# Weight pieces split one stage ahead, and a norm's root taken on four columns

## The diff under test

In `stage_attend`, after the last of its own pieces, the first four pieces of `wq` are loaded into the ring, ScalarE makes their high parts after its last copy of the attention's output, and GpSimd their low parts. Their tiles (`peer_high`, `peer_low`) lie where `bias`, `sc` and `work` of that stage lay. The last addition of squares is left out. TensorE sums the squares with 128 tokens on the partitions into one column for each of four groups of tokens; ScalarE takes the root of 128x4 values, with a root of one column ahead of it (`warm`), VectorE the reciprocal, and spreads the columns over an identity; one product with ones gives the factor in each partition. In `stage_peer` the scaling reads that product from PSUM, and root, reciprocal and the first four splits are gone; the subkeys are loaded first.

```diff
+def peer_source(m, g):
+    return m.weights[S_WQ + g // 4][:, (g % 4) * D:(g % 4 + 1) * D]
...
 def stage_attend(nc, m, h, final_gain, gain):
...
+            for g in (2, 3, 0, 1):
+                sp.wait_ge(lows, TILES - 4 + (g + 2) % 4 + 1)
+                sp.dma_start(raw[:, g, :], peer_source(m, g)).then_inc(m.peer_in[g], 16)
...
+            pool.wait_ge(turned, len(units))
+            for g in range(4):
+                pool.wait_ge(m.peer_highs, g + 1)
+                pool.tensor_tensor(m.peer_low[:, g, :], raw[:, g, :], m.peer_high[:, g, :].bitcast(F32),
+                                   ALU.subtract).then_inc(m.peer_lows, 1)
...
             pe.wait_ge(x_squared, 1)
-            pe.matmul(m.bank[5][:, :], m.ones, sq[:, 0, :], start=True, stop=True)
+            for t in range(TT):
+                for i in range(2):
+                    mm = pe.matmul(m.bank[4][:, t:t + 1], sq[:, i, t * P:(t + 1) * P], m.ones[:, 0:1], start=(i == 0), stop=(i == 1))
+            mm.then_inc(end_sums, 1)
+            pe.wait_ge(end_ready, 1)
+            pe.matmul(m.bank[5][:, :], m.ones, spread_of[:, :, :, :].rearrange("p a b n -> p (a b n)"), start=True, stop=True)
...
             outs_high(len(units) - 1)
+            for g in range(4):
+                act.wait_ge(m.peer_in[g], 16)
+                act.activation(m.peer_high[:, g, :], raw[:, g, :], ACT.Copy).then_inc(m.peer_highs, 1)
+            act.activation(warm[:, :], m.eps[:, :], ACT.Sqrt)
+            act.wait_ge(end_sums, 1)
+            act.activation(end_std[:, :], m.bank[4][:, 0:TT], ACT.Sqrt, bias=m.eps[:, :], scale=1.0 / D).then_inc(end_root, 1)
...
-                if j >= 1:
+                if 1 <= j < DC - 1:
                     chain(dve.tensor_tensor(sq[:, 0, :], sq[:, 0, :], sq[:, 1, :], ALU.add))
             dve.sem_inc(x_squared, 1)
+            dve.wait_ge(end_root, 1)
+            chain(dve.reciprocal(end_std[:, :], end_std[:, :]))
+            dve.tensor_tensor(end_spread, bcast(m.ident, 1, TT), bcast(end_std[:, :], 2, P), ALU.mult).then_inc(end_ready, 1)
 
 def stage_peer(nc, m, h, xT):
...
-            for g in range(CHUNKS):
-                if g >= RING:
-                    wait_low(sp, g - RING)
+            sp.dma_start(subkeys[:, :, :], d.subkeys).then_inc(keys_in, 16)
+            for g in range(RING, CHUNKS):
+                wait_low(sp, g - RING)
...
-            for g in range(BY_POOL):
+            for g in range(RING, BY_POOL):
...
-            act.activation(rstd[:, :], m.bank[5][:, :], ACT.Sqrt, bias=m.eps[:, :], scale=1.0 / D).then_inc(root, 1)
-            split(0)
-            split(1)
-            split(2)
-            split(3)
...
-            dve.wait_ge(root, norm + 1)
-            chain(dve.reciprocal(rstd[:, :], rstd[:, :]))
             for k in range(DC + 2):
                 if k < DC:
                     dve.scalar_tensor_tensor(out=work[:, k, :], in0=xT[:, k, :], scalar=m.vec[:, 4, k:k + 1],
-                                             in1=rstd[:, :], op0=ALU.mult, op1=ALU.mult).then_inc(scaled, 1)
+                                             in1=m.bank[5][:, :], op0=ALU.mult, op1=ALU.mult).then_inc(scaled, 1)
```

More of the change, by code:

```diff
@@ L1426, in stage_attend @@
         raw, raw_in = m.ring, m.ring_in
+        bias, sc = sb("bias", [P, H, BAND]), sb("sc", [P, H, BAND])
+        work = sb("work", [P, DC, T])
         high, low = sb("high", [P, SLOTS_AHEAD, D], F32R), sb("low", [P, SLOTS_AHEAD, D], F32R)
-        work = sb("work", [P, DC, T])
         qT, poolT = work[:, 0:4, :], work[:, 4:8, :]
@@ L1435, in stage_attend @@
         run, tail = m.run, sb("tail", [P, 16])
-        bias, sc, pT = sb("bias", [P, H, BAND]), sb("sc", [P, H, BAND]), sb("pT", [P, 2 * H, P])
+        pT = sb("pT", [P, 2 * H, P])
         less_max, es, den = (sb(v, [P, 2, H // 2]) for v in ("less_max", "es", "den"))
@@ L1444, in stage_attend @@
         first_outs = sb("first_outs", [P, 4, EARLY // 2 * P])
+        warm, end_std = sb("warm", [P, 1]), sb("end_std", [P, TT])
+        end_spread = spread_of[:, :, :, :].rearrange("p a b n -> p (a b) n")
         (highs, lows, done, squares, scaled, rounded, x_lows, q_squares, k_squared, q_sums, k_sums, q_root, k_root,
@@ L1454, in stage_attend @@
         rows_in = [m.sem(f"at_rows{i}") for i in range(TT)]
-        x_squared = m.sem("at_x_squared")
+        x_squared, end_sums, end_root, end_ready = (
+            m.sem(f"at_{x}") for x in ("x_squared", "end_sums", "end_root", "end_ready"))
+        m.peer_in = [m.sem(f"pe_raw{i}") for i in range(4)]
+        m.peer_highs, m.peer_lows = m.sem("pe_highs"), m.sem("pe_lows_pool")
         (mixed, added, summed, sums_sb, first_root, first_scaled, second_root, spread_ready, spread, final) = (
@@ L1936, in stage_peer @@
     iota = m.const[:, C_IOTA:C_IOTA + P]
-    squares, total, root, scaled = m.norm_sems
+    scaled = m.norm_sems[3]
     norm = m.norms
@@ L1953, in stage_peer @@
         raw = m.ring
-        high = sb("high", [P, RING, D], F32R)
-        low = sb("low", [P, RING, D], F32R)
+        high, low = m.peer_high, m.peer_low
+        sb("beneath", [P, 2, RING, D])
         with ExitStack() as part:
             pb = lambda name, shape, dt=F32: part.enter_context(nc.sbuf_tensor("pe_" + name, shape, dt))
-            work, rstd = pb("work", [P, DC, T]), pb("rstd", [P, T])
+            work = pb("work", [P, DC, T])
         with ExitStack() as part:
@@ L1995, in stage_peer @@
         coef_high, coef_low = [coef_high0[:, :, :], tail[0]], [coef_low0[:, :, :], tail[1]]
-        raw_in = [m.sem(f"pe_raw{i}") for i in range(RING)]
-        (highs, lows_pool, lows_dve, done, bank_free, rounded, h_lows, keys_in, q_ready, scored, score_sb, ranked, placed,
+        raw_in, highs, lows_pool = m.peer_in, m.peer_highs, m.peer_lows
+        (lows_dve, done, bank_free, rounded, h_lows, keys_in, q_ready, scored, score_sb, ranked, placed,
          exp_ready, exp_done, turned, turned_sb, row_mm, row_sb, hot_ready, gated, gates_mm, gates_sb, dots, acted,
@@ L2001, in stage_peer @@
             m.sem(f"pe_{x}") for x in (
-                "highs", "lows_pool", "lows_dve", "done", "bank_free", "rounded", "h_lows", "keys_in", "q_ready", "scored",
+                "lows_dve", "done", "bank_free", "rounded", "h_lows", "keys_in", "q_ready", "scored",
                 "score_sb", "ranked", "placed", "exp_ready", "exp_done", "turned", "turned_sb", "row_mm", "row_sb",
@@ L2022, in _ @@
         def _(sp):
-            for g in range(CHUNKS):
-                if g >= RING:
-                    wait_low(sp, g - RING)
+            sp.dma_start(subkeys[:, :, :], d.subkeys).then_inc(keys_in, 16)
+            for g in range(RING, CHUNKS):
+                wait_low(sp, g - RING)
                 if g < V0:
-                    src = m.weights[S_WQ + g // 4][:, (g % 4) * D:(g % 4 + 1) * D]
+                    src = peer_source(m, g)
                 else:
@@ L2031, in _ @@
                 sp.dma_start(raw[:, g % RING, :], src).then_inc(raw_in[g % RING], 16)
-                if g == RING - 1:
-                    sp.dma_start(subkeys[:, :, :], d.subkeys).then_inc(keys_in, 16)
             for k in range(DC):
@@ L2677, in program @@
         h = [keep("h_high", [P, DC, T], F32R), keep("h_low", [P, DC, T], F32R)]
+        with ExitStack() as beneath:
+            m.peer_low, m.peer_high = (beneath.enter_context(nc.sbuf_tensor(x, [P, 4, D], F32R)) for x in ("peer_low", "peer_high"))
         stage_attend(nc, m, h, m.vec[:, 2, :], m.vec[:, 3, :])
```

## The computation

```python
def rms_norm(x, g):
    xf = x.astype(jnp.float32)
    y = xf * lax.rsqrt(jnp.mean(xf * xf, axis=-1, keepdims=True) + EPS)
    return (y * g.astype(jnp.float32)).astype(x.dtype)

def peer(h, wq, subkeys, u_tab, v_tab):
    ...
    q = (ht @ wq).reshape(T, PEER_HEADS, 2, PEER_HALF)
    sc = jnp.einsum('thpd,hpnd->thpn', q, subkeys, preferred_element_type=jnp.float32)
    ...
```

## The kernel as it stood

| what | before |
|---|---|
| median of three runs | 2862.92 us (2860.42 to 2865.39) |
| profiled execution, its own time | 2866.79 us |
| span of its trace | 2865.0 us |
| TensorE busy | 2721.6 us, 95% of the span |
| VectorE busy | 2074.3 us, 72% |
| ScalarE busy | 1376.3 us, 48% |
| GpSimd busy | 955.3 us, 33% |

### Its profile

One profiled execution on the slowest core, in us unless ns is written; L12 is line 12 of the kernel. 1 busy time (PEld: TensorE's weight loads), 2 busy tenths in 40 slices (PEclk: granted clock), 3 DMA queues, 4 the chain that ended last, 5 costly groups with the idle time before them and its releaser, 6 DMA issues. The chain is left out here.

```text
span 2865.0 us, 35826 instructions
## 1 busy us (share of the span) xinstructions
PE 2721.6 (95%) x13903; PEld 2389.2 (83%) x13903; DVE 2074.3 (72%) x2776; ACT 1376.3 (48%) x1849; POOL 955.3 (33%) x496
## 2 busy tenths in 40 slices
PE   6999998896999999998888799999999999999999
PEld 3768876585888888874766689999999999999999
DVE  5466654466898888860564789998888778888884
ACT  3232124523777777750342334468787633333332
POOL 1425442141222222210220347623333334444430
PEclk9999999997999999999889899999999999999999
DMA  7327331114999999984310325579999999999993
GB/s 265 104 103 251 117 101 47 47 59 174 346 376 387 387 362 357 360 308 201 136 44 6 120 94 175 195 265 347 350 349 350 360 359 364 381 362 374 374 350 112
DMA packets 173996, 703.44 MB, mean 246 GB/s; under 512 B 24928, under 2 KB 52224, under 8 KB 140032
## 3 DMA queue, kind: packets, MB, share of 16 engines
q1 hardware_dynamic: 90432, 459.49, 43.9%
q0 software_dynamic: 47232, 142.66, 13.4%
q10 hardware_dynamic: 36160, 98.97, 9.3%
HBM read 657.50 MB, written 72.88 MB: 255 GB/s over the span
## 5 line engine op out<-in xcount | busy, mean ns | idle before, releaser
L134 PE MATMUL psum<-h_high,pe_high 128*128 128x384 f32 (+1 forms) x1664 | 570.7, 343 | 21.7 <-DVE h_low L2426 17.1
L135 PE MATMUL psum<-h_low,pe_high 128*128 128x384 f32 (+1 forms) x1664 | 564.5, 339 | 0.0
L136 PE MATMUL psum<-h_high,pe_low 128*128 128x384 f32 (+1 forms) x1664 | 564.5, 339 | 0.0
L2165 ACT ACTIVATE pe_high<-ring 128x1024 fp32r<-128x1024 f32 x272 | 287.2, 1056 | 329.5 <-PE psum L136 326.0
L2289 DVE TENSOR_TENSOR pe_low<-ring,pe_high 128x1024 fp32r<-128x1024 f32 x216 | 264.3, 1225 | 191.7 <-ACT pe_high L2165 189.0
L128 POOL TENSOR_TENSOR mx_slab_low<-mx_half_slab,mx_slab_high 128x1024 fp32r<-128x1024 f32 x88 | 226.5, 2576 | 410.6 <-ACT mx_slab_high L119 399.1
L134 PEld LDWEIGHTS psum<-h_high,pe_high 128*128 128x128 f32 x1664 | 313.7, 189 | 27.8 <-POOL pe_low L2043 17.9
L1362 DVE TENSOR_TENSOR slab_low_moe<-half_slab_moe,slab_high_moe 128x2048 fp32r<-128x2048 f32 x126 | 285.6, 2288 | 51.7 <-ACT slab_high_moe L1311 51.7
L136 PEld LDWEIGHTS psum<-h_high,pe_low 128*128 128x128 f32 x1664 | 313.2, 188 | 5.3
L135 PEld LDWEIGHTS psum<-h_low,pe_high 128*128 128x128 f32 x1664 | 313.7, 189 | 4.7
L2054 POOL DMA_INDIRECT pe_rows<-in_v_rows,pe_place x128 | 204.5, 1597 | 257.5 <-DVE pe_sums L2396 221.9
(11 more groups left out here) (458 smaller groups left out, 5925.7 us busy)
## 6 DMA issues: line engine op xcount, KB each, us to landing
half_slab_moe<-in_weights SPq DMA_DIRECT2D x128, 1024.0 KB, 7.5
ring<-in_weights SPq DMA_DIRECT2D x162, 512.0 KB, 5.6
hT<-in_weights SPq DMA_DIRECT2D x64, 1024.0 KB, 7.4
ring<-in_v_rows SPq DMA_DIRECT2D x128, 512.0 KB, 7.4
mx_half_slab<-in_weights SPq DMA_DIRECT2D x44, 1024.0 KB, 5.1
gates_rows<-pe_table ACTq DMA_DIRECT2D x12, 2048.0 KB, 10.8
pe_gt<-gates_rows ACTq DMA_DIRECT2D x16, 1536.0 KB, 22.9
gelu_rows<-pe_gl ACTq DMA_DIRECT2D x30, 768.0 KB, 5.9
```

Of the source, the lines that this page charges most:

```text
L134: pe.matmul(out, w[0], x[0], start=start, stop=False)
L135: pe.matmul(out, w[0], x[1], start=False, stop=False)
L136: return pe.matmul(out, w[1], x[0], start=False, stop=stop)
L2165: act.activation(high[:, g % RING, :], raw[:, g % RING, :], ACT.Copy).then_inc(highs, 1)
```

## Measured

The kernel needs nearly the same time, 0.34% less.

The kernel with the change takes 2854.44 us (median of 10 runs, 2851.22 to 2858.46), the kernel before 2865.11 us (10 runs, 2860.42 to 2868.45). The ratio is 0.9966, 95% interval 0.9957 to 0.9974: by the interval 7.4 to 12.3 us less, by the medians 10.7 us. The profiled execution took 2852.98 us, its span is 2851.2 us.

The account below looks back on a forecast made before the run. The prediction took one chain in TensorE's 20.6 us hole between the last two stages as the bound; its new terms put the first product near 1579.7 us, 10 us earlier, giving 2853 us, range 2848.5 to 2858.

Parts of the forecast that it names:

- The overlap read from the profile: Last stage's start: the first three scalings take 8.42 us, later 0.74, slow exactly while GpSimd makes four low parts (10.61 us).
- The shorter root: Before the last stage: root, tiny reciprocal and hops about 0.5 us; before, root 0.69 and reciprocal of 512 columns 3.35.
- The sum of the new chain: Between the last two stages: from squared values at 1570.65 us to the first product near 1579.7, 10 us earlier.
- the product of the columns: In the new chain: eight column products in 16 passes of at most 0.19 us, about 3.1 us.
- the product with ones: In the new chain, after the spreading of the columns: one product priced at 1.12 us.
- The slow first products: Last stage's start: TensorE's slow first products, 0.77 us for the first, remain as they are.
- GpSimd's work in the stage ahead: Stage ahead: 10.6 us from about 1538, slowing VectorE's 0.69 us additions, caught up in 0.57 us or more free per block.
- That the gain reaches the end: After 1610 us TensorE stays full, so what the hole loses should reach the end undiminished.
- The slower end: Stage ahead: late GpSimd differences stretch VectorE's last additions fourfold, weights come late, time near 2870 us; chance of slower 0.03.

## Looking back

### Why the prediction was right

The prediction was 2853 us (2848.5 to 2858), 10 us less; measured were 2854.44 us, 10.7 us less. Its reason, GpSimd's work taken out of the hole between the last two stages, is the main cause. But it names one of two waits, and it priced two terms wrongly whose errors nearly cancel, which is luck. The hole is the time in which TensorE has nothing to do but the norm's sums, counted as in the table.

| from the last tile's addition to TensorE's first product of the last stage | us | time less than before, by medians |
|---|---|---|
| before | 20.50 | |
| only the four weight pieces moved ahead | 12.51 | 8.0 |
| only the root on four columns | 20.50 | none (0.3 more) |
| pieces moved, GpSimd busy with unused differences beside the scaling | 18.75 | 1.8 |
| the whole change | 10.07 | 10.7 |

The whole change is compared with ten runs of the kernel before (2865.11 us), the other rows with 31 runs of it (2865.97 us).

**The main cause.** Moving the loading and splitting of four weight pieces ahead brings 8.0 us by the medians (4.3 to 9.5 by the interval) and 7.99 of the hole, because in the last stage GpSimd's four differences (10.61 us) did harm twice. They stretched VectorE's scaling of the normed tiles: 8.42 us for three steps, 2.08 once GpSimd was still. And they delivered the weights late. With the weights ready and GpSimd kept busy on unused differences, the scaling took 7.03 us and only 1.8 us of the gain were left, while the unused differences are themselves 1.82 us shorter in all (8.79 us): the overlap is shown as a cause. With the weights late and the scaling undisturbed (only the root changed), TensorE waited for the third low part until 1586.4 us and nothing was gained: the lateness is a second wait just beneath the first. In the kernel before, the last thing that TensorE waited for is VectorE's first low part:

```profile
1586.76 2.83 DVE L2426 TENSOR_TENSOR h_low<-pe_work,h_high 128x512 fp32r<-128x512 f32 x1
```

It ended at about 1589.6 us, and three differences of 2.65 us from 1578.43 give about 1586.4 us for the third low part of the weights, an estimate: without the overlap TensorE would have met the other wait, and started only some 3 us earlier. The move takes both away.

**The overlap read from the profile** (three scalings slow exactly while GpSimd works) was right. Two tensors read from SBUF are what it takes: beside GpSimd's differences a scaling that read SBUF took 2.3 us (7.03 for three), one that read its factor from PSUM 0.69 (2.06 for three), a low part with both inputs in SBUF 2.29. The Trainium skill says so, on the page "SBUF — State Buffer", section "Who interferes with whom": a VectorE instruction with two SBUF inputs contends with a GpSimd instruction that reads SBUF, one with at most one SBUF input, outside the modes that use both of VectorE's port pairs, does not. The traces agree, by the 2.29 and 0.69 us. They also show what the stretch is. In five profiles the last VectorE instruction with both inputs in SBUF that GpSimd stretched ended 0.54 to 0.56 us after GpSimd's last difference: 1589.59 against 1589.04 us before, 1589.71 against 1589.16 with only the root changed, 1586.43 against 1585.87 with the pieces moved and GpSimd kept busy, 1585.18 against 1584.63 with the whole change and GpSimd kept busy, 1544.49 against 1543.95 in the stage ahead of the whole change. These ends fit an instruction that waits until the difference beside it has ended and then runs; with differences one after the other, each such instruction costs about one difference. The change therefore protects its scaling twice: GpSimd is away, and the factor comes from PSUM. The prediction saw only the first; with GpSimd kept busy beside the whole change's scaling, the hole grew by 1.61 us only, the stretch of one low part (2.29 us in place of 0.68).

**The shorter root** was counted in one sum with the move. By itself it brings nothing, on top of the move 2.44 us of the hole (12.51 - 10.07). Alone, with the pieces left in the last stage, it shortens VectorE's path, which then isn't the one that ends last, and it puts 3.44 us of work ahead of the stage's start, where the weight loads are issued.

**The sum of the new chain.** From the squares' end (1566.99 us) to the first product it measured 8.66 us, where the forecast start of that product leaves 9.05. The forecast's terms as listed add up to 8.72 only, so some 0.33 us of it stand in no term. Two terms were off and nearly cancel, by luck: the product of the columns measured 1.15 us less, the product with ones 0.95 more. The eight column products took 1.95 us, not 3.1: sixteen passes at 0.12 us each, where the weight load's own duration of 0.19 had been taken as the pace. The product with ones took 2.07 us, not 1.12. Before, it followed the last big product after 2.36 us of idling and had the full clock, 2.4 GHz. Now it comes after the columns and another 1.29 us of idling, and the clock has fallen, as these stretches of the profile show (us, then busy time by engine; the 0.90 and 0.50 are the granted share of TensorE's clock):

```profile
1566.00:1571.00 5.00, 2.60 (x17) 2.37 (x18) 1.83 (x4) 0.26 (x1) 0.00 (x0) 0.90 0.00 0
1571.00:1580.00 9.00, 5.76 (x12) 3.47 (x11) 7.16 (x12) 3.80 (x7) 0.00 (x0) 0.50 0.64 216
```

From 1570.34 to 1572.41 us, the time of this product, the granted clock is 0.50, the lower level of 1.2 GHz. The columns ahead of it are not all of it: with only the pieces moved and no columns, the product again came 2.36 us after the last big one and took 1.64 us, as the clock fell from 1.00 to 0.50 while it ran. The 1.12 us were a price at full clock that the same place in the kernel does not always get.

**The slow first products** were forecast to stay, and did: ten products at the lower of TensorE's two levels, 1.2 GHz, take 1575.65 to 1580.26 us, and took 1589.73 to 1594.31 before. The shorter hole did not spare them.

**GpSimd's work in the stage ahead** was forecast to start at about 1538 us, to slow VectorE's additions and to be caught up. It started at 1534.47 us, in a profile that lies 3.65 us earlier at the last addition, and it stretched one square (both inputs in SBUF) from 0.69 to 2.74 us; the addition that ran beside it, which reads PSUM, took 0.69 as ever; VectorE still idled 3.29 us before the last addition, as before.

**That the gain reaches the end** was right: the hole lost 10.43 us, the medians differ by 10.7. Its reason, a TensorE that stays full behind the hole, holds but for a little: in the 1250 us from 20 us behind the first product on, TensorE idled 6.81 us before and 7.05 now. The waits were there and moved along. The absolute time is 1.4 us above the forecast although the gain is larger, because the forecast started from a median of three runs (2862.92 us) and the ten runs before have 2865.11.

The slower end, in which GpSimd's differences would fall on VectorE's last additions, did not come: GpSimd was done at 1543.95 us, and the last addition starts at 1565.58.

### What to carry to other kernels

Where one engine slows a second and also feeds a third, look for both waits before pricing either: here they end about 3 us apart, and taking away only one is worth little. Work moved ahead of a stage's start, where the start waits for it, delays everything that the stage issues at its start, loads above all; shorten such a chain together with moving the loads, or it may bring nothing. And a VectorE step with both inputs in SBUF on the critical path beside a busy GpSimd is better fed with one operand from PSUM, if a product leaves it there anyway.

### What was not expected of the hardware

- The reciprocal is the dear step of a norm: 3.35 us for 128x512 float32 on VectorE, where a product of two tensors of that size takes 0.69 us; on 128x4 it takes 0.18.
- Eight float32 products of one column (128x128 by 128x1, two passes each) took 1.95 us in all, 0.12 us for a pass, though each weight load's own record elsewhere in the kernel lasts 0.19 us.
- The same product with ones took 1.12 us before, 1.64 with only the pieces moved and 2.07 now, at a granted clock of 1.00, of 1.00 falling to 0.50, and of 0.50. A short run of tiny products ahead of it did not keep the clock up.
- A VectorE instruction with both inputs in SBUF that meets a GpSimd difference ends about 0.55 us after that difference, however early it started: a low part that began 0.26 us before the end took 0.81 us in all, others 1.7 to 2.8.
- GpSimd is slowed in turn, by some 0.45 us for each difference that starts while a VectorE instruction with both inputs in SBUF is held up. With only the root changed, its first two differences of 128x1024 took 4.66 us together and the last two, which start beside a low part, 5.59. With the whole change and GpSimd kept busy on constants, the first two took 3.74 us and the last two, again beside low parts, 4.64. The four in the stage ahead, none of which starts so, took 9.48 us, where the four before took 10.61.
